# One row fewer per head in the expert stage, and the first gate slab asked for at four tiles in a row

## The chip, the cores and the metric

The kernel runs on one core of one Trainium2 chip. The metric is the device time of one execution in microseconds. Before the change three runs took 3494.9, 3499.4 and 3511.38 us, the median is 3499.4.

## What is computed

A model of two layers on 512 tokens of width 1024, in float32. Each layer has a mixer (an RWKV-7 recurrence and an S5 state space), a cross attention to 256 memory rows, and an expert stage, `peer_ffn`. Only the last one matters here:

```python
def peer_ffn(h, wq, keys, u_tab, v_tab):
    ...
        q = (hc @ wq).reshape(PEER_BLOCK, PEER_HEADS, 2, PEER_DHALF)
        sc = jnp.einsum('thcd,hckd->thck', q, keys).astype(jnp.float32)
        s1, i1 = lax.top_k(sc[:, :, 0], PEER_TOPK)
        s2, i2 = lax.top_k(sc[:, :, 1], PEER_TOPK)
        ...
        top, pos = lax.top_k(cand, PEER_TOPK)
        eidx = jnp.take_along_axis(cidx, pos, axis=-1)
        gate = jax.nn.softmax(top, axis=-1)
        ue = jnp.take(u_tab, eidx, axis=0)
        act = jax.nn.gelu(jnp.einsum('thkd,td->thk', ue, hc).astype(jnp.float32))
        ve = jnp.take(v_tab, eidx, axis=0)
        return jnp.einsum('thk,thkd->td', (gate * act).astype(ve.dtype), ve)
```

Eight heads each choose 16 of 128 x 128 = 16384 experts for each token. An expert has a row of 1024 values in the table u and one in the table v.

## The kernel before

**Two ways for the tokens.** 352 of the 512 tokens (`TD`) go the dense way: all 16384 experts are multiplied with them, as 128 tiles of u of 128 experts each (up tiles), and 128 tiles of v (down tiles); gates, which are zero where an expert was not chosen, are multiplied in between. The last 128 tokens go the sparse way: for each of them the chosen rows are gathered. One gather fetches one row of the table for each of the 128 partitions (0.52 MB) and VectorE multiplies it with the token and adds up: a "row". There are 128 rows of u for these tokens and 32 more (8 heads x 4) for the 32 tokens in between, so `ROWS` = 160, and later 128 rows of v. Only the u rows before the down stage are moved by the change.

**Arithmetic.** Each tile is loaded in float32 (0.52 MB), ScalarE makes its high half (`tile_high`, L216), VectorE its low half (`tile_low`, L221), and TensorE multiplies three combinations (L228 to L230), 24 matmuls a tile. There are three buffers (`NRAW`, `NSPLIT` = 3): the high half of tile m + 3 is made when tile m is summed, and the load of tile m is asked for when the low half of tile m - 3 is made. Names alternate between `peer_tile` and `tile` for the three buffers.

**The stream.** 144 tiles (`UPS`): 16 query tiles and 128 up tiles. For each of 8 heads there are two query tiles (512 columns) and ten up tiles (352 columns), twelve in a slot. In a slot VectorE searches one head's top 16 (`search`, some sixty small operations) and, in the gaps of this search, makes the low halves of the slot and `ROWS_BY_HEAD` row products (`gap`, `rows`; the product is L2916). Behind the heads come ten tiles of a bridge, then 22 groups of 16 tokens in which one-hot matrices and matmuls spread the gates (one or two tiles a group, and `ROWS_BY_GROUP` = 0.75 rows), then the tail of the up tiles up to tile 143. The loop of the tail begins at the first tile whose low half is not made yet, which is tile 135, and its row count goes by `ROWS_BY_TILE`, counted from tile 132. What is left of the 160 rows is spread over the first four down tiles (`DOTS_UNTIL` = 4):

```python
            for m in range(done[0], UPS):
                lows(1)
                rows(searched_rows + 4 + int(ROWS_BY_GROUP * GROUPS) + int(ROWS_BY_TILE * (m + 1 - GROUP_AT[GROUPS])))
            early = rows_done[0]
...
                if e < DOTS_UNTIL:
                    rows(early + (ROWS - early) * (e + 1) // DOTS_UNTIL)
```

From down tile 6 on (`adds`) VectorE adds v rows, about one a tile (L2922), until tile 124 of the down stage.

**Queues.** SyncE issues the tile loads, the stores of activations and gates, and the loads of the gate slabs (`gates_in`), each slab in four pieces, in a program order written out by hand (`load`, `store`, `load_slab`; a piece of the first slab is 384 KB or 320 KB and is made of runs of 512 B). All of them are on one DMA queue, q1. GpSimd issues the gathers on q0, row n when row n - 6 is used (`NROW` = 6 buffers), and between them small copies (`place`) and the gathers for the 32 tokens (`gather_parts`) at the row numbers `PLACE_AT`, `PART_GATES_AT` and `PART_GATHER_AT`. The program for TensorE and ScalarE has no rows in it, but ScalarE applies the activation function to all row products ahead of the high half of down tile 5.

**The seam.** Tile 143 is the last up tile. VectorE's first product with gates (`weigh(0)`, L3149) waits for all four pieces of the first slab; it comes behind the rows of tile 143.

Of the kernel before, what the change touches and what calls it, by code (L numbers as in the profile page):

```python
# [1964 lines left out]
def cross_attention(pg, layer):  # L1965
# [299 lines left out]
    for j in range(1, 2 * KD):  # L2265
# [16 lines left out]
PARTS = 4  # L2282
EX_ROUNDS = PH * EX_COLS // PARTS
BATCH = PH // 2
ROWS_BY_HEAD, ROWS_BY_GROUP, ROWS_BY_TILE = 17, 0.75, 1.25
DOTS_UNTIL = 4
ROWS_END = NKEY - 4
PAIRS = ((0, 1, 16), (1, 2, 8), (3, 4, 4), (7, 8, 2), (15, 1, 1))
# [4 lines left out]
SLAB, NSLAB, NACT = 16, 2, 4  # L2293
# [5 lines left out]
TAKEN = [(SLABS - 1, SLAB // 2, SLAB // 2), (SLABS - 1, 0, SLAB // 2), *((s, 0, SLAB) for s in (SLABS - 2, *range(SLABS - 2)))]  # L2299
TAKEN_AT = [sum(some for _, _, some in TAKEN[:j]) for j in range(len(TAKEN))]  # L2300
DOWN = [s * SLAB + first + j for s, first, some in TAKEN for j in range(some)]
PIECES_AT = [(0, 2, 4, 5), (4, 5, 6, 7), *([TAKEN_AT[s - 1] + 1 + j for j in ((2, 5, 8, 11) if TAKEN[s - 1][2] == SLAB else (0, 2, 4, 5))]
                                           for s in range(2, len(TAKEN)))]
LOADED = [i for i in DOWN if i < NKEY - KEPT]
FIRST_LOADED = DOWN.index(LOADED[0])
# [21 lines left out]
PLACE_AT = [min(max(n - 3, hd * ROWS_BY_HEAD), next(j for j in range(ROWS) if ROW_ORDER[j] // TOPK == hd)) if hd > 1 else  # L2327
            min(n, next(j for j in range(ROWS) if ROW_ORDER[j] // TOPK == hd)) for hd, n in enumerate(EXTRA_FROM)]
DOTTED_EXTRA = [ROW_ORDER.index(OWN + BATCH * (b + 1) * EX_COLS - 1) + 1 for b in range(2)]
PART_GATES_AT = (75, 126)  # L2330
PART_GATHER_AT = {51: 0, 94: 1, 106: 2, 114: 3, 129: 4, 132: 5, 135: 6, 138: 7}
PART_STATIONS_AT = ({5: (0, 1), 6: (2,), 7: (3,)}, (4, 6, 9, 13), ((4,), (5,), (6,), (7,)))
PART_SUMS_AT = {(6, 2): 0, (6, 9): 1, (7, 4): 2}
PART_SUMS_IN_SPREAD = {0: 3, 5: 4, 8: 5, 11: 6, 15: 7}
# [32 lines left out]
def peer(pg, layer):  # L2367
# [36 lines left out]
    with ExitStack() as ctx:  # L2404
# [70 lines left out]
        def _(sp):  # L2475
# [6 lines left out]
            def store(m):  # L2482
                kind, e = STREAM[m]
                if kind == "u" and e < NKEY - KEPT:
                    wait_taken(sp, m)
                    sp.dma_start(acts[e], up[e % NUP][:, :]).then_inc(act_stored[e % NUP].sem, 16)
# [6 lines left out]
            def load_slab(s, piece):  # L2493
                if s >= NSLAB:
                    sp.wait_ge(weighed.sem, weighed.at(TAKEN_AT[s - NSLAB + 1]))
                elif s:
                    sp.wait_ge(summed.sem, summed.at(UPS))
                else:
                    for b in range(2):
                        sp.wait_ge(gates_stored[b].sem, gates_stored[b].at(16 * ((TD // SPILL + 1 - b) // 2)))  # L2500
                (at, first, some), groups = TAKEN[s], slice(*PIECES[piece])
                sp.dma_start(slabs[s % NSLAB][:, groups, 0:some * SPILL], gates[at][:, groups, first * SPILL:(first + some) * SPILL]) \
                    .then_inc(slab_loaded[s % NSLAB].sem, 16)
# [10 lines left out]
            for m in range(UPS + NRAW):  # L2514
# [6 lines left out]
                if m >= late:  # L2521
                    store(m - late)
                if m - GROUP_AT[GROUPS] - 7 in PIECES_AT[0]:
                    load_slab(0, PIECES_AT[0].index(m - GROUP_AT[GROUPS] - 7))
            for m in range(UPS + NRAW - late, UPS):
                store(m)
            for e in range(NRAW, NKEY):
# [3 lines left out]
                for s in range(1, len(TAKEN)):  # L2531
                    if e in PIECES_AT[s]:
                        load_slab(s, PIECES_AT[s].index(e))
                if e in FIRST_LOADS and follows:
# [4 lines left out]
        def _(pool):  # L2539
            heads_known = [0]  # L2540

            def place(into, source, k):
                return pool.dma_start(into[:, OWN + k * EX_COLS:OWN + (k + 1) * EX_COLS],
                                      source[EX_AT:P, k * TOPK:(k + 1) * TOPK].rearrange("t (q k) -> t q k", q=EX_PARTS))

            def gather_parts(r):
                if r:
                    pool.wait_ge(part_summed.sem, part_summed.at(r))
                for g in range(PARTS):
                    j = OWN + PARTS * r + g  # L2550
                    pool.indirect_dma_start(part_row[g][:, :], None, dram_rows[1], bass.IndirectOffsetOnAxis(ap=row_at[:, j:j + 1], axis=0)) \
                        .then_inc(part_loaded.sem, 16)

            for n in range(ROWS + OWN):
# [7 lines left out]
                if n in EXTRA_FROM:  # L2562
                    pool.wait_ge(extra_placed.sem, extra_placed.at(16 * (EXTRA_FROM.index(n) + 1)))
                if n in PART_GATES_AT:
                    b = PART_GATES_AT.index(n)
                    pool.wait_ge(found.sem, found.at(b + 1))
                    for k in range(BATCH * b, BATCH * (b + 1)):
                        place(own_gates, extra_gates, k).then_inc(part_placed.sem, 16)
                if n in PART_GATHER_AT:
                    gather_parts(PART_GATHER_AT[n])  # L2570
                if n >= NROW:
# [752 lines left out]
```

## Time and profile before

| | |
|---|---|
| the profiled execution | 3503.8 us, its span 3502.1 us |
| TensorE matmuls busy | 3392.4 us (97%) |
| TensorE weight loads busy | 3106.1 us (89%) |
| VectorE busy | 2946.9 us (84%) |
| ScalarE busy | 1370.5 us (39%) |
| GpSimd busy | 896.3 us (26%) |
| granted TensorE clock, mean | 0.994 |
| DMA | 922.20 MB, mean 263 GB/s |

The two expert stages take about 640 to 1810 us and 2310 to 3480 us. Their parts in the first layer: the head stage to 1056, bridge and groups to 1265, the seam to 1345, the down stage behind it. Matmuls overlap and their ends are modelled, so the busy time of the weight loads tells better than that of the matmuls where TensorE idles. Waits are put down to the one that came last.

### The profile page before, as it was taken

What the parts mean: (1) busy time and instruction counts of PE and PEld (TensorE: products, weight loads), DVE (VectorE), ACT (ScalarE), POOL (GpSimd) and SP (SyncE); (2) the same over time, 40 slices, a digit from 0 to 9 for tenths busy, and PEclk for the clock granted to TensorE, in tenths of its full rate; (3) what the DMA queues carried; (4) which work ended last, traced back from release to release, by engine and by line L of the source; (5) the groups of instructions that cost most, each with busy time, mean ns of one, the idle gap of its engine ahead of it and who ended that gap; (6) DMA issues with size and microseconds to landing.
All of it is one profiled execution on the core that took longest, in us unless ns stands there. A gap on an engine that the chain in (4) does not pass through costs nothing. (4 is left out here: it accounts for less than half of the span.)

```text
span 3502.1 us, 68006 instructions
## 1 busy us (share of the span) xinstructions
PE 3392.4 (97%) x27550; PEld 3106.1 (89%) x27550; DVE 2946.9 (84%) x5651; ACT 1370.5 (39%) x2116; POOL 896.3 (26%) x756
## 2 busy tenths in 40 slices
PE   8899899999999999999999989999999999999998
PEld 5678777899999999999997877789999999999997
DVE  8687574899999978888888757489999997888887
ACT  3541353433334443333344234343333444333333
POOL 2000000144454334333300000004446332433321
PEclk9999999999999999999999999999999999999999
DMA  7820431599999989999952043249999899999995
GB/s 242 307 89 25 135 114 64 172 324 352 330 382 309 362 297 364 389 367 373 372 187 85 14 130 113 74 136 340 351 322 383 319 355 307 364 386 370 378 371 177
DMA packets 362089, 922.20 MB, mean 263 GB/s; under 512 B 34608, under 2 KB 178096, under 8 KB 359088
## 3 DMA queue, kind: packets, MB, share of 16 engines
q1 hardware_dynamic: 268592, 582.20, 48.5%
q0 software_dynamic: 93184, 335.65, 25.2%
q8 instruction: 217, 3.56, 0.4%
q14 instruction: 96, 0.79, 0.1%
HBM read 802.51 MB, written 113.05 MB: 261 GB/s over the span
## 5 line engine op out<-in xcount | busy, mean ns | idle before, releaser
L2578 POOL DMA_INDIRECT row<-in_peer_u_rows,row_at x320 | 429.4, 1342 | 573.8 <-DVE row L2916 499.0
L228 PE MATMUL peer_ps<-peer_h_high,tile_high 128*128 128x352 f32 (+1 forms) x1504 | 498.2, 331 | 12.2 <-DVE tile_low L221 11.9
L229 PE MATMUL peer_ps<-peer_h_low,tile_high 128*128 128x352 f32 (+1 forms) x1504 | 492.8, 328 | 0.0
L230 PE MATMUL peer_ps<-peer_h_high,tile_low 128*128 128x352 f32 (+1 forms) x1504 | 492.4, 327 | 0.0
L221 DVE TENSOR_TENSOR tile_low<-peer_tile,tile_high 128x1024 fp32r<-128x1024 f32 x362 | 439.5, 1215 | 40.1 <-ACT tile_high L216 38.3
L230 PE MATMUL peer_ps<-gate_high,tile_low 128*128 128x352 f32 x1360 | 441.5, 325 | 0.0
L228 PE MATMUL peer_ps<-gate_high,tile_high 128*128 128x352 f32 x1360 | 440.0, 324 | 0.0
L229 PE MATMUL peer_ps<-gate_low,tile_high 128*128 128x352 f32 x1360 | 439.7, 323 | 0.0
L216 ACT ACTIVATE tile_high<-peer_tile 128x1024 fp32r<-128x1024 f32 x362 | 380.1, 1050 | 93.0 <-DMA peer_tile<-in_peer_u 83.7
L216 ACT ACTIVATE gate_high<-weighed 128x352 fp32r<-128x352 f32 x256 | 127.7, 499 | 611.0 <-PE peer_ps L230 411.0
L2916 DVE SCALAR_TENSOR_TENSOR row<-row,h_own 128x1024 f32<-128x1024 f32 x256 | 309.2, 1217 | 8.8 <-DMA row<-in_peer_u_rows,row_at 7.3
L228 PEld LDWEIGHTS peer_ps<-peer_h_high,tile_high 128*128 128x128 f32 x1504 | 283.4, 188 | 32.5 <-DVE tile_low L221 18.2
L230 PEld LDWEIGHTS peer_ps<-peer_h_high,tile_low 128*128 128x128 f32 x1504 | 283.6, 189 | 3.9
L229 PEld LDWEIGHTS peer_ps<-peer_h_low,tile_high 128*128 128x128 f32 x1504 | 283.6, 189 | 3.8
L2730 ACT ACTIVATE up_act<-peer_ps 128x352 f32<-128x352 f32 x220 | 102.5, 466 | 467.9 <-PE peer_ps L230 430.0
L230 PEld LDWEIGHTS peer_ps<-gate_high,tile_low 128*128 128x128 f32 x1360 | 256.4, 189 | 0.0
L229 PEld LDWEIGHTS peer_ps<-gate_low,tile_high 128*128 128x128 f32 x1360 | 255.5, 188 | 0.0
L228 PEld LDWEIGHTS peer_ps<-gate_high,tile_high 128*128 128x128 f32 x1360 | 255.4, 188 | 0.0
L228 PE MATMUL peer_ps<-peer_h_high,peer_tile_high 128*128 128x352 f32 (+1 forms) x736 | 247.6, 336 | 2.6 <-DVE peer_tile_low L221 2.6
L229 PE MATMUL peer_ps<-peer_h_low,peer_tile_high 128*128 128x352 f32 (+1 forms) x736 | 244.1, 332 | 0.0
L230 PE MATMUL peer_ps<-peer_h_high,peer_tile_low 128*128 128x352 f32 (+1 forms) x736 | 243.8, 331 | 0.0
L221 DVE TENSOR_TENSOR gate_low<-weighed,gate_high 128x352 fp32r<-128x352 f32 x256 | 133.7, 522 | 129.7 <-ACT tile_high L216 82.0
(569 smaller groups left out, 7975.1 us busy)
## 6 DMA issues: line engine op xcount, KB each, us to landing
peer_tile<-in_peer_u SPq DMA_DIRECT2D x256, 512.0 KB
peer_tile<-in_peer_v SPq DMA_DIRECT2D x256, 512.0 KB
gates<-gates_out SPq DMA_DIRECT2D x44, 1024.0 KB
acts<-up_act SPq DMA_DIRECT2D x220, 176.0 KB
act_in<-acts SPq DMA_DIRECT2D x220, 176.0 KB
gates_in<-gates SPq DMA_DIRECT2D x28, 768.0 KB
gates_in<-gates SPq DMA_DIRECT2D x28, 640.0 KB
in_w<-in_w_in SPq DMA_DIRECT2D x32, 512.0 KB
```

The lines of the kernel that those rows point to most:

```text
L216: return act.activation(out, value, ACT.Copy)
L221: return dve.tensor_tensor(out, value, high.bitcast(F32), ALU.subtract)
L228: pe.matmul(out, wh, mh, start=first, stop=False)
L229: pe.matmul(out, wh, ml, start=False, stop=False)
L230: return pe.matmul(out, wl, mh, start=False, stop=last)
L2578: pool.indirect_dma_start(row_of(n)[:, :], None, table, bass.IndirectOffsetOnAxis(ap=row_at[:, row_col(n):row_col(n) + 1], axis=0)) \
L2730: act.activation(up[i % NUP][:, :], ps[m % NPS][:, 0:TD], ACT.Gelu_apprx_tanh).then_inc(taken.sem, 1)
L2916: last = dve.scalar_tensor_tensor(out=x, in0=x, scalar=1.0, in1=(h_own if j < OWN else h_extra)[:, :], op0=ALU.mult, op1=ALU.mult, accum_o ...
```

## The change

It changes four lines of constants. `ROWS_BY_HEAD` goes from 17 to 16 and `ROWS_BY_TILE` from 1.25 to 1.5. `PIECES_AT[0]` goes from (0, 2, 4, 5) to (0, 1, 2, 3): the four pieces of the first slab are asked for at m = 139, 140, 141, 142 instead of 139, 141, 143, 144, m being the tile whose load is issued just before. `PART_GATES_AT` and `PART_GATHER_AT` are row numbers and are given new ones. Rows done: after the heads 119 becomes 112, after the groups 139 becomes 132, after the tail 154 becomes 150, and the first four down tiles have 10 rows in place of 6. The order of the rows (`ROW_ORDER`) and the places (`PLACE_AT`) are computed from the constants and follow.

```diff
--- before.py
+++ after.py
@@ -2282,7 +2282,7 @@
 PARTS = 4
 EX_ROUNDS = PH * EX_COLS // PARTS
 BATCH = PH // 2
-ROWS_BY_HEAD, ROWS_BY_GROUP, ROWS_BY_TILE = 17, 0.75, 1.25
+ROWS_BY_HEAD, ROWS_BY_GROUP, ROWS_BY_TILE = 16, 0.75, 1.5
 DOTS_UNTIL = 4
 ROWS_END = NKEY - 4
 PAIRS = ((0, 1, 16), (1, 2, 8), (3, 4, 4), (7, 8, 2), (15, 1, 1))
@@ -2299,7 +2299,7 @@
 TAKEN = [(SLABS - 1, SLAB // 2, SLAB // 2), (SLABS - 1, 0, SLAB // 2), *((s, 0, SLAB) for s in (SLABS - 2, *range(SLABS - 2)))]
 TAKEN_AT = [sum(some for _, _, some in TAKEN[:j]) for j in range(len(TAKEN))]
 DOWN = [s * SLAB + first + j for s, first, some in TAKEN for j in range(some)]
-PIECES_AT = [(0, 2, 4, 5), (4, 5, 6, 7), *([TAKEN_AT[s - 1] + 1 + j for j in ((2, 5, 8, 11) if TAKEN[s - 1][2] == SLAB else (0, 2, 4, 5))]
+PIECES_AT = [(0, 1, 2, 3), (4, 5, 6, 7), *([TAKEN_AT[s - 1] + 1 + j for j in ((2, 5, 8, 11) if TAKEN[s - 1][2] == SLAB else (0, 2, 4, 5))]
                                            for s in range(2, len(TAKEN)))]
 LOADED = [i for i in DOWN if i < NKEY - KEPT]
 FIRST_LOADED = DOWN.index(LOADED[0])
@@ -2327,8 +2327,8 @@
 PLACE_AT = [min(max(n - 3, hd * ROWS_BY_HEAD), next(j for j in range(ROWS) if ROW_ORDER[j] // TOPK == hd)) if hd > 1 else
             min(n, next(j for j in range(ROWS) if ROW_ORDER[j] // TOPK == hd)) for hd, n in enumerate(EXTRA_FROM)]
 DOTTED_EXTRA = [ROW_ORDER.index(OWN + BATCH * (b + 1) * EX_COLS - 1) + 1 for b in range(2)]
-PART_GATES_AT = (75, 126)
-PART_GATHER_AT = {51: 0, 94: 1, 106: 2, 114: 3, 129: 4, 132: 5, 135: 6, 138: 7}
+PART_GATES_AT = (71, 119)
+PART_GATHER_AT = {48: 0, 89: 1, 100: 2, 108: 3, 122: 4, 125: 5, 128: 6, 131: 7}
 PART_STATIONS_AT = ({5: (0, 1), 6: (2,), 7: (3,)}, (4, 6, 9, 13), ((4,), (5,), (6,), (7,)))
 PART_SUMS_AT = {(6, 2): 0, (6, 9): 1, (7, 4): 2}
 PART_SUMS_IN_SPREAD = {0: 3, 5: 4, 8: 5, 11: 6, 15: 7}
```

## Rows read from the trace of the kernel before

**Rows 1.** Windows: busy us of engines (instructions), PEclk, DMA share, GB/s.

```profile
750.00:1000.00 250.00, 247.77 (x1479) 234.11 (x1478) 248.98 (x808) 92.08 (x128) 122.83 (x101) 1.00 0.96 345
1400.00:1650.00 250.00, 250.00 (x1546) 250.00 (x1546) 217.42 (x264) 94.14 (x130) 81.56 (x70) 1.00 1.00 378
2450.00:2650.00 200.00, 197.55 (x1163) 185.94 (x1162) 199.17 (x635) 74.21 (x102) 94.19 (x80) 1.00 0.95 336
```

**Rows 2.** Waits of weight loads, head stage, first layer: us, times, longest.

```profile
PEld peer_ps L228 <- DVE tile_low L221: 8.4, 11, 1.4
...
PEld peer_ps L228 <- DVE peer_tile_low L221: 0.7, 4, 0.2
```

**Rows 3.** The same waits, head stage, second layer.

```profile
PEld peer_ps L228 <- DVE tile_low L221: 5.6, 8, 1.0
...
PEld peer_ps L228 <- DVE peer_tile_low L221: 0.9, 4, 0.3
```

**Rows 4.** Timeline, ScalarE taking query tiles (start, us, line, xcount [idle before]).

```profile
753.83 0.60 ACT L2724 ACTIVATE queries<-peer_ps 128x512 f32<-128x512 f32 x1 [3.89 <-PE peer_ps L230]
...
800.19 0.60 ACT L2724 ACTIVATE queries<-peer_ps 128x512 f32<-128x512 f32 x1 [3.92 <-issue]
...
805.63 0.60 ACT L2724 ACTIVATE queries<-peer_ps 128x512 f32<-128x512 f32 x1 [3.89 <-PE peer_ps L230]
```

**Rows 5.** Timeline, TensorE, the scoring of one head and the next matmul.

```profile
813.16 1.95 PE L2620 MATMUL peer_ps<-keys,queries 128*128 128x128 f32 x16
814.86 0.41 PE L228 MATMUL peer_ps<-peer_h_high,peer_tile_high 128*128 128x352 f32 x1
```

**Rows 6.** Timeline, TensorE, first matmul of tile 142, first layer.

```profile
1306.62 0.43 PE L228 MATMUL peer_ps<-peer_h_high,tile_high 128*128 128x352 f32 x1 [2.79 <-DVE tile_low L221]
```

**Rows 7.** Windows, one of 4 us behind that wait.

```profile
1308.00:1312.00 4.00, 4.00 (x19) 4.00 (x18) 4.00 (x7) 0.30 (x1) 3.35 (x2) 0.65 0.79 262
```

**Rows 8.** Waits of weight loads at the seam, second layer.

```profile
PEld peer_ps L228 <- DVE tile_low L221: 1.1, 1, 1.1
PEld peer_ps L228 <- DVE peer_tile_low L221: 0.6, 1, 0.6
```

**Rows 9.** Timeline, VectorE, one row product and what follows.

```profile
800.56 1.21 DVE L2916 SCALAR_TENSOR_TENSOR row<-row,h_own 128x1024 f32<-128x1024 f32 x1
801.70 0.07 DVE L2916 DVE_READ_ACCUMULATOR row<-row,h_own 128x1 f32 x1
```

**Rows 10.** Timeline, GpSimd, one of the gathers between 1273 and 1286.

```profile
1279.71 1.98 POOL L2578 DMA_INDIRECT row<-in_peer_u_rows,row_at  x1 [0.30 <-issue]
```

**Rows 11.** DMA queues, 1290 to 1296: packets, MB, share of 16 engines.

```profile
q0 software_dynamic: 550, 2.00, 83.7%
q1 hardware_dynamic: 619, 0.39, 20.9%
```

**Rows 12.** Timeline, ScalarE, the last up tile is taken.

```profile
1316.19 0.47 ACT L2726 ACTIVATE acts_kept<-peer_ps 128x352 f32<-128x352 f32 x1 [1.36 <-PE peer_ps L230]
```

**Rows 13.** Timeline, VectorE, first products with gates and tile 148.

```profile
1311.06 0.95 DVE L3149 TENSOR_TENSOR weighed<-acts_kept,gates_in 128x352 f32<-128x352 f32 x2
...
1328.92 1.22 DVE L221 TENSOR_TENSOR tile_low<-peer_tile,tile_high 128x1024 fp32r<-128x1024 f32 x1
```

**Rows 14.** Timeline, SyncE's queue in the tail of the up tiles.

```profile
1283.79 0.38 SPq L2502 DMA_DIRECT2D gates_in<-gates  x1
1287.29 6.64 SPq L2480 DMA_DIRECT2D peer_tile<-in_peer_u  x2
1294.03 0.38 SPq L2502 DMA_DIRECT2D gates_in<-gates  x1
...
1296.83 1.25 SPq L2502 DMA_DIRECT2D gates_in<-gates  x1
```

**Rows 15.** Timeline, ScalarE splitting tiles 141 and 142.

```profile
1293.49 1.06 ACT L216 ACTIVATE peer_tile_high<-peer_tile 128x1024 fp32r<-128x1024 f32 x1 [0.76 <-DMA peer_tile<-in_peer_u]
...
1304.25 1.06 ACT L216 ACTIVATE tile_high<-peer_tile 128x1024 fp32r<-128x1024 f32 x1 [7.66 <-DMA peer_tile<-in_peer_u]
```

## Prediction, made blind

> **What bounds the kernel now.** The windows come first. In the head stage of the first expert block (750 to 1000 us) VectorE is busy 249.0 of 250 us, while the weight loads of TensorE fill only 234.1; in the down stage (1400 to 1650) the weight loads fill all 250 and VectorE 217 [rows 1]. So the head stage is VectorE's and the down stage is TensorE's. The waits of the weight loads say what VectorE costs in the head stage: 8.4 + 0.7 = 9.1 us for low halves in the first layer [rows 2], 5.6 + 0.9 = 6.5 us in the second [rows 3]. That, and not VectorE's 99%, is the ceiling for what unloading VectorE can return there. TensorE's floor is near: a slot (one head) is ten up tiles of 24 x 0.1617 = 3.88 us (250 us over 1546 loads [rows 1]), two query tiles of 805.63 - 800.19 = 5.44 us, and one scoring of 814.86 - 813.16 = 1.70 us, together 51.4 us; the slot read takes 805.63 - 753.83 = 51.80 us [rows 4, 5]. The second place is the seam between up and down tiles, the one place late in a block where TensorE waits: 2.79 us before tile 142 (m counts the stream of 144 query and up tiles) and then a stretch at half clock (granted clock 0.65 over 4 us, of the two levels 1.2 and 2.4 GHz for part of it, so 4 x 0.35 = 1.4 us lost) in the first layer; in the second layer 1.1 and 0.6 us for two low halves [rows 6 to 8].
>
> **Part 1: seven row products leave the head slots.** From 17 to 16 rows per head over the seven slots with rows, so 119 to 112 rows are done when the search ends. A row holds VectorE for 801.70 - 800.56 = 1.14 us with its accumulator read [rows 9]. That is 7 x 1.14 = 8.0 us of VectorE per layer. Of it TensorE can take at most the 9.1 and 6.5 us that it waited [rows 2, 3]. Slots in which TensorE already runs at its floor return less: the slot read has only 51.8 - 51.4 = 0.4 us above it. What it doesn't return it keeps as lead, since low halves run up to three tiles ahead, and a later slot uses that lead. I take 7.5 us for the first layer and 6.3 for the second, 13.8 in all. Bounds: 4 us a layer, if the lead is lost at the end of each slot, and the whole 8.0 and 6.5, so 8 to 14.5. SyncE's and GpSimd's commands move with the rows: the part gathers, the part gates and the placings are shifted by the same three to seven rows (75 to 71, 126 to 119, 51 to 48, and so on), so each meets its semaphore about as early in its slot as before; I cost that at nothing, and what hides it is that GpSimd runs six row buffers ahead. Seven gathers fewer in the head stage also ease its DMA, which is at 0.96 [rows 1]; that is worth something only where VectorE no longer is the limit, and I give it nothing.
>
> **Part 2: where the seven rows go.** The loop behind the gates begins with tile 135 (nine tiles are left, since three are already split). By the formula it took 5, 1, 1, 1, 2, 1, 1, 1, 2 rows = 15 and takes 6, 1, 2, 1, 2, 1, 2, 1, 2 = 18. The other four fall to the first four down tiles: 1, 2, 1, 2 becomes 2, 3, 2, 3.
>
> The three in the tail cost VectorE nothing that counts: a tile needs 1.14 + 2 x 1.14 = 3.4 us of TensorE's 3.88. They do cost DMA. GpSimd issues gathers back to back from 1273 to 1286 (1.98 us and 0.30 between [rows 10]), so three further gathers of 0.52 MB come behind 1286, where the DMA is full: 2.39 MB moved in 6 us is 398 GB/s [rows 11]. Each is 0.52 / 0.398 = 1.3 us, 3.9 us for the three.
>
> The four in the down tiles are on VectorE's path. The last up tile (143) was taken from TensorE at 1316.19 [rows 12], about 0.1 us behind its last matmul, so tile 148, the fifth down tile, is due at 1316.1 + 4 x 3.88 = 1331.6. Its low half started at 1328.92 and ended at 1330.14 [rows 13]: a margin of 1.5 us. Four more rows push it by 4 x 1.14 = 4.6 us. So TensorE waits 4.6 - 1.5 = 3.1 us in each layer, 6.2 in all. Tiles 149 and 150 have no rows beside them and VectorE recovers. ScalarE stands in order behind the activation of the row products (it waits for the last row ahead of the high half of tile 149), which shifts with the rows; it comes after the delayed tile 148 and I give it nothing more. Bounds: 0, if VectorE gains the lead elsewhere, to 4.6 + 2 x 1.3 = 7.2 us a layer, if in addition two of the late gathers hold up a tile.
>
> **Part 3: the pieces of the first gate slab.** Asked for at m = 139, 140, 141, 142 in place of 139, 141, 143, 144. On SyncE's queue the tile load of m goes out ahead of the piece of m. Before, piece 1 went out at 1283.79 behind the load of 141, piece 2 at 1294.03 behind that of 143, piece 3 at 1296.83 behind that of the first down tile [rows 14]. Now piece 1 stands ahead of the load of 141, piece 2 ahead of that of 142, and piece 3 ahead of that of 143. Nothing waited for these pieces in the trace: the product with them came at 1311.06 [rows 13], 14 us behind the last request. So the earlier request has no wait to remove. It has a price. Tile 141 was split at 1293.49 and tile 142 at 1304.25, both as soon as they landed [rows 15]: 142 was asked for at 1287.29 [rows 14] and took 17 us. In the six us from 1290 on, the gathers' queue q0 moved 2.00 MB in 550 packets and the tile queue q1 0.39 MB in 619 packets [rows 11]. The queues take turns by packets; the gathers' are of 4 KB and a piece's of 512 B, so a piece of 384 KB takes about 6 us while gathers are queued and 384 KB / 398 GB/s = 1 us when they are not.
>
> By the Trainium skill, DMA: Bandwidth & Descriptors, section Queues, rings and completion order, a DMA engine round-robins between the queue rows that have work, at packet granularity. The packet counts of the two queues agree [rows 11]. It speaks against this change: by bytes alone an earlier piece would cost its 1 us, by turns it costs up to 6, the price of the first rival.
>
> The stall limits itself. VectorE takes the rows in order, so when it waits for tile 141 or 142 no row is used, GpSimd issues nothing, q0 runs dry and pieces pass at full rate. So of 3.9 us of gathers and a piece or two ahead I take not 10 us but 1.5 more in the first layer, where the old stall of 2.8 us is partly the same time, and 2.0 in the second. Bounds: -4.2 in the first layer (the stall of 2.8 and 1.4 us of half clock go, if two short waits take its place or none does) and -1.7 in the second, to +6 in each.
>
> **Sum.** -13.8 + 2 x 3.1 + 1.5 + 2.0 = -4.1 us. The profiled execution took 3503.8 us, 4.4 above the median of the runs shown (3499.4). It becomes 3499.7 by the sum, and the median 3495.3; I give 3495.
>
> **Rivals.**
> (a) The pieces cost their full turn. Place: the load of 142 behind piece 2, with gathers still queued. Price: 6 us in each layer in place of 1.5 and 2.0, and the half clock stretch of 1.4 us in the second layer too: -13.8 + 12 + 6.2 + 1.4 = +5.8, 3505. It decides when the seam loses more than 13.8 / 2 = 6.9 us a layer together with the row products. For it: the packet counts of rows 11. Against it: the self-limit above. Chance 0.22.
> (b) The seam costs nothing and heals: down-tile margins hold, and tile 142 comes in time. -13.8 and up to 2.8 + 1.4 = 4.2 more: 3481 to 3486, say 3484. For it: VectorE idles in the down stage (33 of 250 us [rows 1]). Against it: the margin of 1.5 us. Chance 0.17.
> (c) The change doesn't unload the head stage as it says: TensorE's floor holds each slot and leads are lost, 8 us instead of 13.8, with the seam as forecast: +1.7, 3501. Chance 0.11.
>
> **Numbers.** Forecast (3488 to 3499) 0.50; the three rivals 0.50 together. The range 3483 to 3509 leaves out the low part of (b) and the bounds of (a) at which both seams cost 7.2 + 6 us (+12.6, 3512). A measurement of this kernel tells 0.5% (17.5 us) from no change. Faster by more than that (under 3482) needs (b) with all its bounds: 0.04. Slower by more (over 3517) needs (a) with its bounds in both layers and the low gain of (c): 0.04. Within it: 0.92.
>
> **What would show it.** Head stage: the weight loads' waits for low halves fall from 9.1 and 6.5 us to under 2 each, and the stage is 7.5 and 6.3 us shorter. If it is shorter by 4, (c). Seam: the wait for tile 141 or 142 is 3 to 6 us in both layers; over 8, (a); gone, (b). Down tiles: a new wait of about 3 us for the low half of tile 147 or 148, TensorE behind VectorE. If TensorE waits there for nothing, my margin was wrong. The tiles behind it, to the end of the block, should be the same. The forecast is wrong as a whole if the head stage's gain doesn't show or if a stage outside the expert block moves.

## The result and the profile after

The changed kernel takes 3513.85 us (median) beside 3502.61 for the one before: 1.0031 times the time, 95% interval 1.0023 to 1.0039. It is slower by 11.2 us: less than 0.5%, but clear of no change by the interval, and outside the range given. Two of the twenty executions after (3746 and 4388 us) ran in a slow state, at a granted clock of 0.85 and 0.71, and are left out of the ratio. The profiled execution took 3520.47 us (before: 3503.8).

Windows of the kernel after, in the columns of [rows 1]:

```profile
750.00:1000.00 250.00, 249.49 (x1493) 236.82 (x1492) 246.62 (x807) 92.47 (x130) 117.48 (x95) 1.00 0.95 335
1265.00:1350.00 85.00, 78.22 (x465) 77.07 (x463) 62.09 (x95) 28.70 (x44) 43.52 (x30) 0.94 0.95 338
```

and the seam (1265 to 1350) of the kernel before, with a window of 4 us ahead of that of [rows 7]:

```profile
1265.00:1350.00 85.00, 82.21 (x501) 81.92 (x500) 61.70 (x91) 32.02 (x48) 35.24 (x25) 0.98 0.94 324
...
1304.00:1308.00 4.00, 1.39 (x7) 1.39 (x8) 2.66 (x4) 2.82 (x4) 0.02 (x1) 0.93 0.80 233
```

In the head stage the weight loads fill 236.8 us where they filled 234.1 [rows 1]: the stage got faster, as meant. In the 85 us of the seam they fall from 81.9 to 77.1 and the clock from 0.98 to 0.94. Waits of the weight loads, kernel after: head stage of the first layer, of the second, seam of the first, of the second (us, times, longest):

```profile
PEld peer_ps L228 <- DVE tile_low L221: 3.1, 4, 1.0
...
PEld peer_ps L228 <- DVE peer_tile_low L221: 0.2, 1, 0.2
```

```profile
PEld peer_ps L228 <- DVE tile_low L221: 1.9, 3, 0.8
PEld peer_ps L228 <- DVE peer_tile_low L221: 0.2, 1, 0.2
```

```profile
PEld peer_ps L228 <- DVE peer_tile_low L221: 5.0, 2, 4.5
PEld peer_ps L228 <- DVE tile_low L221: 3.0, 2, 2.1
```

```profile
PEld peer_ps L228 <- DVE peer_tile_low L221: 7.0, 3, 3.9
PEld peer_ps L228 <- DVE tile_low L221: 3.7, 2, 2.5
```

Head stage: 9.1 us [rows 2] became 3.3, 6.5 [rows 3] became 2.1. Seam: 3.1 us (one wait, [rows 6] in another view) became 8.0, and 1.7 [rows 8] became 10.7.

For the balance I read the start of the first matmul of tiles 0, 96, 135, 144, 156 and 271 (m of the stream; 144 is the first down tile) from TensorE's timeline; the differences are good to about 0.2 us. Three of these starts, kernel after, tiles 135, 144 and 156:

```profile
1277.49 0.32 PE L228 MATMUL peer_ps<-peer_h_high,peer_tile_high 128*128 128x352 f32 x1
...
1319.45 0.32 PE L228 MATMUL peer_ps<-gate_high,peer_tile_high 128*128 128x352 f32 x1
...
1370.89 0.32 PE L228 MATMUL peer_ps<-gate_high,peer_tile_high 128*128 128x352 f32 x1
```

The tail is 1319.45 - 1277.49 = 42.0 us, the first twelve down tiles 51.4. The same differences for both kernels, in us, layer 1 / layer 2:

| | before | after | change |
|---|---|---|---|
| head stage (0 to 96) | 426.4 / 423.7 | 420.6 / 419.4 | -5.8 / -4.3 |
| bridge and groups (96 to 135) | 227.7 / 228.1 | 228.2 / 229.8 | +0.5 / +1.7 |
| tail (135 to 144) | 39.4 / 36.4 | 42.0 / 41.1 | +2.6 / +4.7 |
| first twelve down tiles | 46.6 / 46.6 | 51.4 / 53.4 | +4.8 / +6.8 |
| the other down tiles | 448.1 / 448.1 | 448.5 / 448.1 | +0.4 / 0 |

Together +11.4 us (2371.0 to 2382.4). Outside these stages the program is the same; there the profile of after was a few us longer (the part ahead of the first stage 6.4 us), which I take for the spread between executions, since the timed difference is 11.2. For the same reason a sum of one profile and a timed difference agree only to some 8 us in the runs below, and I use the profile for places and the timed ratio for the total.

How far one profile's stage can be trusted, the other runs tell. With seventeen rows a head (five profiles) the head stage takes 424.0 to 426.5 us in layer 1 and 423.6 to 424.7 in layer 2; with sixteen (seven profiles) 418.9 to 420.9 and 418.9 to 421.4. So the gain of 10.1 us in the head stages repeats. Bridge and groups take 225.7 to 230.3 over all fourteen profiles, so the 2.2 us in that line of the table lie within the spread.

Where the tail lost, TensorE's and ScalarE's timelines of after show:

```profile
1305.10 0.66 PE L228 MATMUL peer_ps<-peer_h_high,peer_tile_high 128*128 128x352 f32 x1 [4.24 <-DVE peer_tile_low L221]
...
1338.19 0.49 PE L228 MATMUL peer_ps<-gate_high,tile_high 128*128 128x352 f32 x1 [1.76 <-DVE tile_low L221]
```

```profile
1302.73 1.06 ACT L216 ACTIVATE peer_tile_high<-peer_tile 128x1024 fp32r<-128x1024 f32 x1 [9.10 <-DMA peer_tile<-in_peer_u]
```

ScalarE had waited 9.1 us for tile 141 to land. The wait named VectorE's is a DMA's: the low half follows the high half, which waited for the load. The wait before tile 148 (1338.19) is the one the prediction named: from 1322 us on VectorE had no pause over 0.4 us ahead of it. Behind these two waits and that for tile 141 of layer 2 the clock falls, windows of 4 us:

```profile
1304.00:1308.00 4.00, 2.90 (x10) 2.91 (x11) 3.33 (x5) 0.56 (x2) 1.54 (x1) 0.53 1.07 376
1308.00:1312.00 4.00, 4.00 (x18) 4.00 (x17) 3.34 (x4) 2.07 (x4) 1.77 (x3) 0.61 0.84 303
...
1336.00:1340.00 4.00, 2.24 (x10) 1.95 (x9) 3.91 (x6) 1.51 (x3) 1.51 (x2) 0.80 1.06 388
1340.00:1344.00 4.00, 4.00 (x21) 4.00 (x20) 0.85 (x2) 1.45 (x2) 0.00 (x0) 0.77 1.04 392
...
2976.00:2980.00 4.00, 1.92 (x6) 1.93 (x7) 3.21 (x4) 1.12 (x2) 0.57 (x1) 0.60 1.05 379
2980.00:2984.00 4.00, 4.00 (x16) 4.00 (x16) 2.54 (x4) 2.37 (x3) 2.05 (x2) 0.55 1.00 373
```

At the lower of the clock's two levels (1.2 in place of 2.4 GHz, for part of each window) they lose about 4 x (0.47 + 0.39) = 3.4 us behind tile 141 of layer 1, 4 x (0.20 + 0.23) = 1.7 behind tile 148, and 3.4 behind tile 141 of layer 2, part of it under the waits themselves. In layer 2 a further tile was late (tile 150, timeline of TensorE, and of ScalarE ahead of it):

```profile
3022.22 0.43 PE L228 MATMUL peer_ps<-gate_high,peer_tile_high 128*128 128x352 f32 x1 [2.40 <-DVE peer_tile_low L221]
```

```profile
3019.02 0.50 ACT L216 ACTIVATE gate_high<-weighed 128x352 fp32r<-128x352 f32 x1 [7.29 <-DMA peer_tile<-in_peer_v]
```

Not every wait brings such a stretch. Behind the waits of 2.5 us before tile 148 and 2.4 us before tile 150 of layer 2 the clock stays at 1.00:

```profile
3012.00:3016.00 4.00, 4.00 (x26) 4.00 (x26) 2.46 (x4) 0.00 (x0) 0.00 (x0) 1.00 1.04 392
...
3024.00:3028.00 4.00, 4.00 (x27) 4.00 (x26) 4.00 (x6) 2.24 (x4) 1.77 (x2) 1.00 0.97 377
```

### The profile page after: what moved, and what is told of

It is laid out like the page before. It is cut to its first block and busy times, and to the rows that moved or that the text cites. A ratio compares the mean times of both kernels' runs of the same rounds, so it can differ in the third digit from the quotient of the medians.

```text
span 3518.7 us, 68006 instructions
## 1 busy us (share of the span) xinstructions
PE 3398.7 (97%) x27550; PEld 3115.1 (89%) x27550; DVE 2948.7 (84%) x5651; ACT 1370.0 (39%) x2116; POOL 888.7 (25%) x756
## 5 line engine op out<-in xcount | busy, mean ns | idle before, releaser
L2916 DVE SCALAR_TENSOR_TENSOR row<-row,h_own 128x1024 f32<-128x1024 f32 x256 | 308.5, 1220 | 11.1 <-DMA row<-in_peer_u_rows,row_at 10.9
L221 DVE TENSOR_TENSOR peer_tile_low<-peer_tile,peer_tile_high 128x1024 fp32r<-128x1024 f32 x182 | 221.6, 1217 | 36.2 <-ACT peer_tile_high L216 29.9
```

The costliest lines, as they stand in the source:

```text
L221: return dve.tensor_tensor(out, value, high.bitcast(F32), ALU.subtract)
L2916: last = dve.scalar_tensor_tensor(out=x, in0=x, scalar=1.0, in1=(h_own if j < OWN else h_extra)[:, :], op0=ALU.mult, op1=ALU.mult, accum_o ...
```

## The experiments

Theory after the result: rows in the tail cost their gather's DMA time, rows in the down tiles VectorE's and DMA's. Rivals: the earlier pieces do it (rival (a)); each moved gather costs its 1.3 us wherever it goes.

**Rows without pieces, and pieces without rows.** The kernel after with the old pieces:

```diff
-PIECES_AT = [(0, 1, 2, 3), ...
+PIECES_AT = [(0, 2, 4, 5), ...
```

> The changed kernel with the pieces of the first gate slab asked for as before (0, 2, 4, 5); only the rows are moved. Theory A (rows): the loss at the seam comes from the moved rows, through gathers that make the wait for a tile longer and through row products that make TensorE wait at the first down tiles, and half clock stretches follow those waits. Then the waits at down tiles of about 3.5 us a layer stay, the seam still loses 6 to 11 us a layer against before, and the time stays 5 to 12 us above before. Theory P (pieces): the earlier pieces make the loss. Then the wait at tile 141 or 142 is back to 3 us, no half clock stretch is added, the seam loses about 3 us a layer for the down tiles, and the time is 5 us below before.

Measured: 1.003 (1.0019 to 1.0041), stage sum 2385.3. Tail 41.3 / 39.8, down tiles 55.9 / 54.4: the down tiles are dearer than in the kernel after (51.4 / 53.4), with waits of 3.4 us before tile 150 in layer 1 and 2.8 us before tile 148 in layer 2. The profiled execution was the slowest of its twelve (3523.49 us), so I don't read a gain of the earlier pieces from this. The kernel before with the new pieces:

```diff
-PIECES_AT = [(0, 2, 4, 5), ...
+PIECES_AT = [(0, 1, 2, 3), ...
```

> The kernel before with the four pieces asked for at four tiles in a row, rows as before. Theory A: the pieces add under 2 us to the wait at tile 141 or 142 in each layer, no wait appears at the down tiles, the time is within 4 us of before, a little more if a half clock stretch joins. Theory P: the wait grows to 5 us or more in each layer and the time rises by 6 to 12 us.

Measured: 1.0015 (1.0005 to 1.0025), but a stage sum of 2372.0, only 1.0 above before; the stall moved from tile 142 to 141 (2.8 us) in the first layer, and no half clock stretch follows it:

```profile
1308.00:1312.00 4.00, 4.00 (x27) 4.00 (x27) 3.01 (x4) 1.42 (x3) 2.67 (x2) 1.00 0.83 275
```

The rows alone give the whole slowdown. The 5 us that the timing shows for the pieces alone stand in no stage of the profile; they stay open. Nor do the two add up: 10.5 us for the rows and 5.3 for the pieces stand beside 10.9 for both.

**Ten rows in the down tiles, a light tail.** The kernel before, 11 rows in the tail, 10 in the first four down tiles:

```diff
-ROWS_BY_HEAD, ROWS_BY_GROUP, ROWS_BY_TILE = 17, 0.75, 1.25
+ROWS_BY_HEAD, ROWS_BY_GROUP, ROWS_BY_TILE = 17, 0.75, 0.95
```

> The kernel before with ROWS_BY_TILE 0.95 in place of 1.25 and nothing else: 17 rows a head stay, the tail of the up tiles has 11 rows in place of 15 and the first four down tiles have 10 in place of 6, as in the changed kernel. Theory A, VectorE's share: waits for low halves of tiles 146 to 148 of 3 to 3.5 us a layer in spite of four gathers fewer ahead of the seam; the wait at tile 142 (2.8 us) shrinks or goes, as the gathers are fewer; the head stage is as before; the time is 3 to 8 us above before. Theory D (DMA alone): the number of gathers ahead decides everything, so with four fewer in the tail the seam gets shorter, no wait at the down tiles over 1 us, the time 2 to 6 us below before.

Measured: 1.0011 (0.9999 to 1.0023). Tail 34.8 / 34.8, the floor of nine tiles (9 x 3.88); first down tiles 48.6 / 49.8. Waits of the weight loads at the seam, first layer:

```profile
PEld peer_ps L228 <- DVE tile_low L221: 1.8, 2, 1.1
PEld peer_ps L228 <- DVE peer_tile_low L221: 0.2, 1, 0.2
```

Ten rows, as in the kernel after, cost 2.0 / 3.2 us here, not 4.8 / 6.8: how dear they are depends on how full the tail ahead of them is. Little of it is VectorE's: the wait before tile 148 is 0.7 / 0.8 us; the larger ones, 1.1 us before tile 151 in layer 1 and 2.4 before tile 150 in layer 2, are for a piece of gates and for a tile that landed late. The stage sum, 2367.1, is 3.9 below before, which the timing doesn't bear out.

**Work of VectorE without its gathers.** The kernel before, with the low half of each of the first four down tiles made twice:

```diff
                 split_low(dve, gl[m % NSPLIT][:, :], mixed[e % 2][:, :], gh[m % NSPLIT][:, :])
+                if e < DOTS_UNTIL:
+                    link(split_low(dve, wl[m % NSPLIT][:, :], raw[m % NRAW][:, :], wh[m % NSPLIT][:, :]))
```

> The kernel before with the low half of each of the first four down tiles computed twice: four operations of about 1.2 us more on VectorE at the place of the four added row products, and no gather more or less anywhere. This prices VectorE's share by itself. Theory A1 (VectorE's time at these tiles makes the wait there, if TensorE's stall ahead has used up the lead): waits of 2 to 3.5 us a layer at tiles 146 to 148, the first twelve down tiles take 49 to 50 us in place of 46.6, the time rises 4 to 8 us. Theory D (the wait there is for DMA): no wait at 146 to 148, 46.6 us, time as before.

Measured: 1.003 (1.0019 to 1.0041), some 10 us, of which the first down tiles show 50.1 / 50.1, +3.5 in each layer. VectorE's doubled low half of tile 146 (both operations in one line), and the wait of TensorE that follows:

```profile
1322.40 2.48 DVE L221 TENSOR_TENSOR tile_low<-peer_tile,tile_high 128x1024 fp32r<-128x1024 f32 x2
```

```profile
1324.93 0.43 PE L228 MATMUL peer_ps<-gate_high,tile_high 128*128 128x352 f32 x1 [1.41 <-DVE tile_low L221]
```

Four operations of VectorE (4 x 1.24 = 5.0 us) with no DMA cost 3.5 us there: a loss of this size at the down tiles needs no gather, and it is close to what the kernel after waits for the low halves of tiles 146 and 148, 3.0 and 3.7 us. The places aren't quite the same: the doubled half of tile 144 delays tile 144 itself, and in layer 1 TensorE waits 2.3 us there, which the table's stages count to the tail (37.0 / 38.7).

**More rows in the tail.** The kernel after, old pieces, 24 rows in the tail and 4 in the down tiles:

```diff
-ROWS_BY_HEAD, ROWS_BY_GROUP, ROWS_BY_TILE = 16, 0.75, 1.5
+ROWS_BY_HEAD, ROWS_BY_GROUP, ROWS_BY_TILE = 16, 0.75, 2
-PIECES_AT = [(0, 1, 2, 3), ...
+PIECES_AT = [(0, 2, 4, 5), ...
```

> 16 rows a head, pieces as before, ROWS_BY_TILE 2: the tail has 24 rows and the first four down tiles have 4, one each (before: 15 and 6; changed kernel: 18 and 10). It sets the gathers ahead of tile 142 against the row products behind it. If the number of gathers in the tail decides the stall there: the tail from tile 135 to 144 takes 44 us or more in both layers (41 to 42 in the changed kernel, 34.8 with 12 rows), mostly in waits at tiles 138 to 143, and the twelve down tiles 46.6 to 48 with no wait at 146 to 148. If the row products at the down tiles were the whole matter: tail as before (36 to 39), down 46.6, and the time 6 us below before. I expect the first, the time 0 to 8 us above before.

Measured: 1.0042 (1.0027 to 1.0056). Down tiles 46.6 / 46.6, back at the floor; tail 48.0 / 48.9. Its waits at the seam, and ScalarE:

```profile
PEld peer_ps L228 <- DVE tile_low L221: 9.0, 4, 3.6
PEld peer_ps L228 <- DVE peer_tile_low L221: 1.2, 1, 1.2
```

```profile
1295.42 1.06 ACT L216 ACTIVATE tile_high<-peer_tile 128x1024 fp32r<-128x1024 f32 x1 [6.46 <-DMA peer_tile<-in_peer_u]
...
1306.70 1.06 ACT L216 ACTIVATE tile_high<-peer_tile 128x1024 fp32r<-128x1024 f32 x1 [7.30 <-DMA peer_tile<-in_peer_u]
```

These two are tiles 140 and 142: here the tiles come late, not VectorE. The first of the long waits, 3.5 us in layer 1 and 2.6 in layer 2, is another matter:

```profile
1278.94 0.66 PE L228 MATMUL peer_ps<-peer_h_high,tile_high 128*128 128x352 f32 x1 [3.22 <-DVE tile_low L221]
```

It stands before tile 136. The formula puts 2 x 4 = 8 rows between the low halves of tiles 135 and 136; their products hold VectorE from 1266.7 to 1277.7, the last two waiting for their gathers, while the high half of tile 136 was ready from 1269.4 on. So part of what 24 rows cost is VectorE's.

Over all profiles the tail takes 34.8 to 35.0 us with 11 or 12 rows, 36.4 to 40.4 with 15 (mean 38.0), 39.8 to 42.4 with 18 (mean 41.2), and 48.0 to 48.9 with 24. From 12 rows to 15 and from 15 to 18 that is 3.1 to 3.2 us for three rows, some 1.05 us a row, with the half clock stretches in it; no wait stands before tile 136 in those runs. It is near the 1.3 us that [rows 11] give for a gather. From 18 to 24 it is 1.2 us a row, with VectorE's share in it.

**Fewer rows in the tail, the rest over more down tiles.** The kernel after with old pieces, 15 rows in the tail and 13 over eight down tiles:

```diff
-ROWS_BY_HEAD, ROWS_BY_GROUP, ROWS_BY_TILE = 16, 0.75, 1.5
-DOTS_UNTIL = 4
+ROWS_BY_HEAD, ROWS_BY_GROUP, ROWS_BY_TILE = 16, 0.75, 1.25
+DOTS_UNTIL = 8
-PIECES_AT = [(0, 1, 2, 3), ...
+PIECES_AT = [(0, 2, 4, 5), ...
```

> 16 rows a head, pieces as before, ROWS_BY_TILE 1.25 as before (15 rows in the tail), and the 13 rows left are spread over the first eight down tiles in place of four (DOTS_UNTIL 8). A down tile then has 1 or 2 rows: 2.1 us of low halves and product with gates and at most 2.3 us of rows on VectorE, on average 1.6 rows or 4.0 us against TensorE's 3.88. Theory A: the head stage keeps its gain of 4 to 6 us a layer, the waits at the down tiles fall to under 1.5 us a layer, the seam costs what it did before or 2 us more; the time is 4 to 8 us below before. Theory D (the DMA is full through the seam, seven more gathers cost 1.3 us each wherever they go): the seam loses 7 to 9 us a layer and the time is at or above before.

Measured: 1.0001 (0.9989 to 1.0013), as fast as before, not 4 to 8 us faster: tail 40.4 / 37.2, down tiles 48.9 / 51.1, with waits of 1.5 and 3.0 us before tile 151, which landed late.

The kernel before (17 rows) with 11 rows in the tail and 10 over eight down tiles, so that the head stage stays as it was:

```diff
-ROWS_BY_HEAD, ROWS_BY_GROUP, ROWS_BY_TILE = 17, 0.75, 1.25
-DOTS_UNTIL = 4
+ROWS_BY_HEAD, ROWS_BY_GROUP, ROWS_BY_TILE = 17, 0.75, 0.95
+DOTS_UNTIL = 8
```

> 17 rows a head and pieces as before; ROWS_BY_TILE 0.95 (11 rows in the tail, four fewer gathers ahead of tile 142) and the ten rows left over the first eight down tiles in place of four. In the run with 0.95 and four down tiles the tail lost its stall (34.8 us from tile 135 to 144 in place of 39.4 and 36.4) and the down tiles took 48.6 and 49.8 us in place of 46.6. Theory A: with eight tiles the down part is back to 46.6 to 47.5, so the expert stages are 4 to 6 us shorter together and the time 4 to 6 us below before. Theory D: the down part waits for tiles that the DMA brings late (150, 151), 48 to 50 us, and the time is within 2 us of before.

Measured: 0.9982 (0.9973 to 0.9991). Tail 34.8 / 34.8, down tiles 46.6 / 46.6, no wait at the seam: a seam without loss, and nothing else changed.

The kernel after with old pieces, 12 rows in the tail and 16 over twelve down tiles:

```diff
-ROWS_BY_HEAD, ROWS_BY_GROUP, ROWS_BY_TILE = 16, 0.75, 1.5
-DOTS_UNTIL = 4
+ROWS_BY_HEAD, ROWS_BY_GROUP, ROWS_BY_TILE = 16, 0.75, 1.0
+DOTS_UNTIL = 12
-PIECES_AT = [(0, 1, 2, 3), ...
+PIECES_AT = [(0, 2, 4, 5), ...
```

> 16 rows a head, pieces as before, ROWS_BY_TILE 1.0 (12 rows in the tail), the 16 rows left over the first twelve down tiles. Theory A: the head stages keep 5.4 and 4.3 us of gain, the tail loses its stall (34.8 us in both layers, a gain of 4.6 and 1.6), the down part costs up to 2 us a layer; the time is 8 to 13 us below before. Theory D: seven gathers more in or behind the tail cost 1.3 us each in both layers, so the seam loses 9 us a layer against the run with 17 and 0.95, and the time is 2 to 8 us above before.

Measured: 3489.59 us, 0.9963 (0.9949 to 0.9977): this one beats both kernels. Its head stage, 418.8 / 419.7, keeps the gain of the change, and its seam is at the floor in both layers:

```profile
1265.00:1350.00 85.00, 85.00 (x533) 85.00 (x530) 66.63 (x101) 33.51 (x50) 35.81 (x27) 1.00 0.97 349
```

All 85 us are filled with weight loads, at full clock, with DMA at 0.97 and more rows beside the down tiles than in the kernel after. That the gathers moved there cost 1.3 us each wherever they go is thus refuted.

**The change as it is, only spread.** The kernel after (18 rows in the tail, new pieces), its ten rows over twelve down tiles:

```diff
-DOTS_UNTIL = 4
+DOTS_UNTIL = 12
```

> The changed kernel with one constant more: the ten rows left go over the first twelve down tiles and not four (DOTS_UNTIL 12). Tail and pieces as in the changed kernel, so its stall at tile 141 (4.6 and 3.9 us) and the half clock stretch behind it should stay: tail 41 to 42 us. The waits at 146 to 148 (3.5 and 4.3 us) should go: twelve down tiles 46.6 to 48 us in place of 51.4 and 53.4. So the expert stages are 8 to 10 us shorter than in the changed kernel, the time 0 to 4 us above or below before. If the tile loads are late there by themselves (DMA), the down part stays over 50 us.

Measured: 0.9991 (0.9982 to 1.0001). Down tiles 46.6 / 46.6, tail 40.8 / 42.4, its wait before tile 141 as it was (4.3 and 4.1 us). Waits at the seam, first layer:

```profile
PEld peer_ps L228 <- DVE peer_tile_low L221: 4.5, 2, 4.3
```

One constant takes back the down tiles' whole loss; what is left of the seam's is the tail's.

**The new pieces with the light tail.** The sixteen-row kernel of the light tail, with the pieces of the change:

```diff
-PIECES_AT = [(0, 2, 4, 5), ...
+PIECES_AT = [(0, 1, 2, 3), ...
```

> The kernel with 16 rows a head, 12 rows in the tail and the rest over twelve down tiles, whose seam ran without a wait, now with the four pieces asked for at four tiles in a row. If the early pieces cost only while many gathers are queued, the tail stays at 34.8 to 35.5 us and the time at 13 us below before. If they cost their turns at any rate, a wait of 1.5 us or more comes back at tile 141 in both layers.

Measured: 3489.36 us, 0.995 (0.9935 to 0.9964); tail 34.9 / 35.0. With few gathers queued the pieces cost nothing in the tail; in layer 1 there was a wait of 0.9 us before tile 158.

**Fifteen rows per head**, 12 rows in the tail, 23 over sixteen down tiles (part rows moved as in the change):

```diff
-ROWS_BY_HEAD, ROWS_BY_GROUP, ROWS_BY_TILE = 16, 0.75, 1.5
-DOTS_UNTIL = 4
+ROWS_BY_HEAD, ROWS_BY_GROUP, ROWS_BY_TILE = 15, 0.75, 1.0
+DOTS_UNTIL = 16
-PIECES_AT = [(0, 1, 2, 3), ...
+PIECES_AT = [(0, 2, 4, 5), ...
-PART_GATES_AT = (71, 119)
+PART_GATES_AT = (67, 112)
-PART_GATHER_AT = {48: 0, 89: 1, 100: 2, 108: 3, 122: 4, 125: 5, 128: 6, 131: 7}
+PART_GATHER_AT = {45: 0, 84: 1, 94: 2, 102: 3, 115: 4, 118: 5, 121: 6, 124: 7}
```

> 15 rows a head (14 row products out of each head stage), ROWS_BY_TILE 1.0, pieces as before, the 23 rows left over the first sixteen down tiles; the row numbers of the part gathers and gates shifted likewise. This asks why the head stage gave 5.8 and 4.3 us and not 7.5 and 6.3. Theory F (floor of TensorE): the waits for low halves that were left in the head stage (3.3 and 2.1 us) go to under 0.7, the head stage is 2.5 and 1.5 us shorter than with 16, and no more. Theory G (DMA of tiles takes over as the limit): waits of 2 us or more stay, put down to low halves whose tile landed late. The seam: theory A 2 to 4 us a layer more than with 16 rows, theory D 9 us a layer more.

Measured: 0.9961 (0.9948 to 0.9974). The head stage takes 418.0 / 418.0, and no weight load there waits for a low half any more: 418.0 is TensorE's floor, so 8.4 / 5.7 us are all that the stage had to give. The other down tiles rise from 448.1 to 453.3 / 452.5, and all of that stands at tiles 157 to 159, the last with u rows beside them: TensorE waits 3.3 and 3.0 us for tile 159, which landed late, with a half clock stretch behind it. First layer:

```profile
PEld peer_ps L228 <- DVE peer_tile_low L221: 3.3, 1, 3.3
```

```profile
1364.00:1368.00 4.00, 3.54 (x13) 3.54 (x14) 3.69 (x8) 2.10 (x4) 1.88 (x2) 0.57 0.68 232
```

From tile 162 to tile 271 it takes 419.5 us in both layers, exactly as the kernel before and the sixteen-row kernel with the light tail. The same with the rows spread over 24 down tiles:

```diff
-DOTS_UNTIL = 16
+DOTS_UNTIL = 24
```

> 15 rows a head, 12 rows in the tail, the 23 rows left over 24 down tiles in place of 16. With 16 tiles TensorE waited 3.3 and 3.0 us at tile 159 for a tile that the DMA brought late. With one row a tile, as the v rows behind them have, this wait should go: head stages 418.0 us, seam 81.4, down stage 448.1 in both layers, the time 15 to 20 us below before. If fewer tiles for the 128 v rows make those stand closer (1.3 a tile) and TensorE waits there, the down stage is over 450 and the time is that of the run with sixteen or worse.

Measured: 0.9975 (0.9964 to 0.9986); the wait before tile 159 is gone, yet the other down tiles take 453.7 / 456.3. Now the loss is spread over tiles 189 to 253 as many waits, the longest of 2.2 us. ScalarE's waits (1345 to 1820), and a window of this run and of the sixteen-row kernel with the light tail:

```profile
ACT gate_high L216 <- DMA peer_tile<-in_peer_v: 186.0, 70, 5.7
```

```profile
1350.00:1750.00 400.00, 396.64 (x2438) 393.94 (x2438) 356.43 (x442) 146.51 (x203) 203.23 (x125) 1.00 1.00 385
```

```profile
1350.00:1750.00 400.00, 400.00 (x2474) 400.00 (x2473) 354.67 (x431) 149.45 (x207) 169.84 (x118) 1.00 1.00 383
```

The 128 v rows begin two tiles behind the last u rows and end at tile 124, so spreading the u rows packs the v rows: 128 / 110 = 1.16 a tile in the sixteen-row kernel with the light tail, 128 / 106 = 1.21 with fifteen rows over sixteen tiles, 128 / 98 = 1.31 over 24. The first two cost nothing from tile 162 on, the third 5.6 and 8.3 us. So the room for v rows ends between 1.21 and 1.31 a tile. In the stretch of u rows 16 / 12 = 1.33 a tile went without loss over twelve tiles, and 23 / 16 = 1.44 over sixteen didn't. The share of DMA time is 1.00 with the loss and without it, so it doesn't tell the two apart.

## Why the prediction missed

The gain was forecast too high and the loss too low. The waits at the seam came out close to their forecast; what failed there is that nothing stood in the sum for what came with them: stretches at half clock, and one more late tile.

**Bound and first part.** The head stage was VectorE's, as read, and its gain lies in the stage named. Its size was too high: 13.8 us forecast, 5.8 + 4.3 = 10.1 measured, which is the fall of the waits (5.8 and 4.4). The step that failed is the lead: "What it doesn't return it keeps as lead ... and a later slot uses that lead". Waits of 3.3 and 2.1 us stood, over the "under 2 us each" that the forecast named, although 8.0 us of VectorE's work were gone, so at least part of the lead isn't carried on. The own floor is 418.0, as the runs with fifteen rows show. Rival (c), 8 us, is nearer to it than the forecast. Cost of the miss: 3.7 us. The bridge and groups, costed at nothing, took 2.2 more, within the spread of the profiles.

**The tail.** "I take ... 1.5 more in the first layer ... and 2.0 in the second" came out at +2.6 and +4.7, 3.8 us too low. The waits grew by 1.4 (3.1 to 4.5) and 2.2 (1.7 to 3.9), close to what I gave them. What the step left out is the stretch at half clock behind them: some 1.7 us lost in layer 1 (4 x 0.35 by [rows 7] and 4 x 0.07 in the window ahead of it) became about 3.4, and in layer 2, where there was none, another 3.4, part of each under the wait itself. Rival (a) had it as a price of 1.4, and only for layer 2. That "the stall limits itself" isn't seen either: three more rows cost 2.6 and 4.7 us, over all profiles some 1.05 us a row from 12 to 18 rows, and no less from 18 to 24.

**The down tiles.** "So TensorE waits 4.6 - 1.5 = 3.1 us in each layer" came out at +4.8 and +6.8, 5.4 us too low. The wait itself was right: before tiles 146 and 148 TensorE waited 3.0 and 3.7 us for low halves. The miss is what the step gave nothing: 1.7 us at half clock behind tile 148 in layer 1, and 2.4 us for tile 150 in layer 2, late by DMA. That "Tiles 149 and 150 have no rows beside them and VectorE recovers" holds for VectorE, and not for the load. The margin of 1.5 us [rows 12, 13] was read behind a stall of 2.8 us and served because the stall stayed; without a stall ahead the same ten rows made VectorE late by only 0.7 and 0.8 us. That run takes away the stall and the gathers ahead together, so the share of each stays open.

For the seam together: forecast 3.5 + 6.2 = 9.7 us, measured 18.9, which holds 1.4 + 2.2 + 3.0 + 3.7 = 10.3 us of the kinds of wait forecast, about 1.7 + 3.4 + 1.7 = 6.8 more lost at half clock (in part under the waits), and 2.4 for tile 150. Why the clock fell behind some waits and not behind others is open.

**The pieces.** Costed within the tail's 1.5 and 2.0, with 6 us a layer as rival (a). Rows alone give 1.003, as rows with pieces (1.0031), and the light tail loses nothing by them. Rival (a) is refuted as a mechanism, although its sign was met: the seam lost 7.4 and 11.5 us, more than the 6.9 a layer at which it was to decide, and the rows alone did it. So that sign couldn't tell the two apart. By the Trainium skill, DMA: Bandwidth & Descriptors, section Queues, rings and completion order, the queues take turns by packets; the packet counts of [rows 11] agree. What followed for the time was not the price of a piece: the stall moved by one tile, from 142 to 141.

**The sum.** Forecast -4.1, measured +11.4: 3.7 (head) + 2.2 (groups) + 3.8 (tail) + 5.4 (down tiles) + 0.4 = 15.5. The places were right; head, tail and down tiles were all off to the same side. The terms of head, tail and down tiles each measured within their own bounds; the bridge and groups had none. The range was too narrow because it took the bounds of tail and down tiles for cases that seldom meet, although a late tail makes the down tiles dearer. The three rivals didn't hold the outcome either: the highest of them was 3505.

## What to carry to other kernels

When work is moved off a bound stage, look first at where it lands: the same head stage gives 0.9963 with a light tail and the rest over twelve down tiles, and 1.003 when ten rows crowd four tiles behind a tail whose DMA is full. Count its DMA as well as its engine time at each landing place, and don't use a margin measured behind a stall once the stall may change. Where the rows of a trace show a lower clock behind a wait, give each further wait a price from nothing to such a stretch (here 1.7 to 3.4 us), since in this kernel some brought one and others of like length didn't. Look for the tile at which a loss stands before a cause is named: the same 5 us of loss in the down stage was one late tile in one run and many small waits in another.

## What was not expected of the hardware

- TensorE at 1.2 GHz behind short waits: the wait of 3.1 us before tile 142 of the kernel before came with 2 x 4 x (0.07 + 0.35) = 3.4 us at half clock, those of 4.5 and 3.9 us before tile 141 of after with about 2 x 3.4 = 6.8 us each, and that of 2.1 us before its tile 148 with 3.4. So what a wait costs is not its own length alone. Nor does its length tell whether the clock falls: behind 2.8 us before tile 141 (pieces alone) and behind 2.5 and 2.4 us in layer 2 of after the granted clock stayed at 1.00.
- A gather of 0.52 MB costs the stream some 1.05 us in a crowded tail (12 to 18 rows) and nothing in the light one with sixteen rows over twelve down tiles. The seam's DMA share is 0.95 in the kernel after and 0.97 in the light one; the share alone doesn't tell whether there is room.
